# Four-layer transformer in one kernel: three output stores move to SyncE, the last layer's third tile is closed by column halves, and the second layer's first four weight slabs are multiplied together

### What is the reference?

```python
def rms_norm(x, g):
    xf = x.astype(jnp.float32)
    y = xf * lax.rsqrt(jnp.mean(xf * xf, axis=-1, keepdims=True) + EPS)
    return (y * g.astype(jnp.float32)).astype(x.dtype)

def chunked_gmlp(x, w_in, ln_g, ln_b, w_s, b_s, w_out):
    b, s, _ = x.shape
    nc = s // GMLP_CHUNK
    u, v = jnp.split(jax.nn.gelu(x @ w_in), 2, axis=-1)
    v = layer_norm(v, ln_g, ln_b).reshape(b, nc, GMLP_CHUNK, GMLP_GROUPS, GMLP_GROUP_DIM)
    causal = jnp.tril(jnp.ones((GMLP_CHUNK, GMLP_CHUNK), dtype=bool))
    ws = jnp.where(causal, w_s, jnp.zeros_like(w_s))
    mixed = jnp.einsum('gts,bnsgc->bntgc', ws, v) + b_s.T[:, :, None]
    return (u * mixed.reshape(b, s, GMLP_WIDTH)) @ w_out

def conv_ffn(x, w_up, conv_w, conv_b, w_down):
    h = x @ w_up
    ch = h.shape[-1]
    h = lax.conv_general_dilated(h, conv_w[:, None, :], window_strides=(1,), padding=((CONV_WIDTH - 1, 0),),
                                 dimension_numbers=('NWC', 'WIO', 'NWC'), feature_group_count=ch) + conv_b
    gate, val = jnp.split(h, 2, axis=-1)
    return (jax.nn.silu(gate) * val) @ w_down

# reference, per layer i
h = rms_norm(x, pre_mix)
m = mixer(h)                     # kind i % 3
x = x + rms_norm(m, post_mix)
x = x + rms_norm(conv_ffn(rms_norm(x, pre_ffn), *ffns[i]), post_ffn)
```

### Which lines change?

It makes four edits. The stores of output tiles 0, 1 and 2 are issued by SyncE after its last weight load, no longer by ScalarE between its other work. The third tile (tile 2) of the last layer is finished by column halves on TensorE, ScalarE and VectorE, as the seam into layer 2 does it. At the seam into layer 2, VectorE splits slab n+2 behind the halves of tile 2 and no longer ahead of them. In layer 1 the first four slabs are multiplied together: one matmul of 512 columns in place of two of 256, a tile of tokens at a time, begun when slab n+3 is split; the Gelu behind it goes by tiles.

```diff
-        HALVED = [2 * L for L in range(1, DEPTH) if KINDS[L] == 2]
+        HALVED = [2 * L for L in range(1, DEPTH) if KINDS[L] == 2] + [2 * DEPTH]
...
+            for t in range(TT - 1):
+                sp.wait_ge(x_new, TT * (2 * DEPTH - 1) + t + 1)
+                sp.dma_start(out[0, toks(t), :], x[:, t, :]).then_inc(out_done, 16)
             sp.wait_ge(x_new, TT * 2 * DEPTH + 1)
...
-                def store(t):
-                    sc.wait_ge(x_new, TT * (k - 1) + t + 1)
-                    sc.dma_start(out[0, toks(t), :], x[:, t, :]).then_inc(out_done, 16)
...
             def gmlp_in(L):
                 n = BASE[L]
-                for p in range(4):
+                for t in range(TT):
+                    if t < TT - 1:
+                        sc.wait_ge(in_mm, t + 1)
+                    else:
+                        sc.wait_ge(w_used, n + EARLY)
+                    sc.activation(vbuf[:, t, 0:SEQ], ps[:, t, :], ACT.Gelu_apprx_tanh).then_inc(v_ev, 1)
+                    split_hi(n + t + AHEAD)
+                for p in range(2, 4):
                     sc.wait_ge(w_used, n + 2 * p + 2)
...
                 if not pre:
                     root_post(1)
-                    store(0)
                     second(5)
-                    store(1)
                     for j in range(6, STEPS):
                         second(j)
                         pa(j)
-                    root_post(2)
-                    store(2)
+                    root_halves(2)
                     last_tile()
...
# VectorE, last layer
-                    y(2)
-                    add(2)
+                    halves(2)
                     last_tile()
...
# VectorE, the seams
                 split_early(n + 1)
-                split_early(n + 2)
                 if KINDS[L + 1] == 2:
                     halves(2)
+                    split_early(n + 2)
                     split_early(n + 3)
...
                 else:
+                    split_early(n + 2)
                     y(2)
                     add(2)
                     y(3)
...
+            def norms_and_four(k, n):
+
+                four = flat_act_r.rearrange("p (g q d) -> p g q d", g=3, q=4)
+
+                def tile(t):
+                    pe.wait_ge(h_made, TT * k + t + 1)
+                    o = ps[:, t, :].rearrange("p (g s c) -> p g s c", g=2, s=2)
+                    for q in range(KT):
+                        cols = slice(q * P, (q + 1) * P)
+                        hi, lo = h_hi[:, q, toks(t)], h_lo[:, q, toks(t)]
+                        whi, wlo = four[:, 0:3:2, 0:2, cols], four[:, 0:3:2, 2:4, cols]
+                        pe.matmul(o, hi, whi, start=q == 0, stop=False)
+                        pe.matmul(o, hi, wlo, start=False, stop=False)
+                        last = pe.matmul(o, lo, whi, start=False, stop=q == KT - 1)
+                    if t < TT - 1:
+                        last.then_inc(in_mm, 1)
+                    else:
+                        last.then_inc(w_used, EARLY)
+
+                pe.wait_ge(early_lo, early_made(n + 3))
+                tile(0)
+                transposes(k, 2)
+                tile(1)
+                transposes(k, 3)
+                tile(2)
+                tile(3)
...
                 if L + 1 < DEPTH and KINDS[L + 1] == 2:
                     norms_and_latents(2 * L + 2, BASE[L + 1])
+                elif L + 1 < DEPTH and KINDS[L + 1] == 1:
+                    norms_and_four(2 * L + 2, BASE[L + 1])
```

More of the change, by code:

```diff
@@ L283, in build @@
         isc_causal = sem("isc_causal")
-        kvp_mm = sem("kvp_mm")
+        in_mm = sem("in_mm")
         kvp_ev = sem("kvp_ev")
@@ L305, in build @@
         EARLY = 4
-        HALVED = [2 * L for L in range(1, DEPTH) if KINDS[L] == 2]
+        HALVED = [2 * L for L in range(1, DEPTH) if KINDS[L] == 2] + [2 * DEPTH]
         SQUARES = TT + 2 * TT * (2 * DEPTH - 1) + TT - 1 + len(HALVED)
         def half_squares(k):
-            return TT + 2 * TT * (k - 1) + 4 + HALVED.index(k)
+            return TT + 2 * TT * (k - 1) + (4 if k < 2 * DEPTH else 2) + HALVED.index(k)
         EARLY_TILES = {}
@@ L995, in last_tile @@
                     sc.dma_start(out[0, toks(t), 0:SEQ], x[:, t, 0:SEQ]).then_inc(out_done, 16)
-                return root_post, root_pre, hi, store, last_tile, root_halves
+                return root_post, root_pre, hi, last_tile, root_halves
             def norms(k, n):
-                root_post, root_pre, hi, store, last_tile, root_halves = norm_steps(k, n)
+                root_post, root_pre, hi, last_tile, root_halves = norm_steps(k, n)
                 if k == 0:
@@ L1247, in dsa_in @@
                     else:
-                        sc.wait_ge(kvp_mm, o // 8 * 7 + o % 8 + 1)
+                        sc.wait_ge(in_mm, TT - 1 + o // 8 * 7 + o % 8 + 1)
                     dst = act[:, K_AT + o, :] if o < 8 else vbuf[:, (o - 8) // 2, (o % 2) * SEQ:(o % 2 + 1) * SEQ]
@@ L1891, in gmlp_in @@
                     split_lo(n + 2 * p + 1 + AHEAD)
-                ve.wait_ge(v_ev, 4)
+                ve.wait_ge(v_ev, TT + 2)
                 for t in range(TT):
@@ L2836, in gmlp_in @@
                 for p in range(2, 4):
-                    pe.wait_ge(v_ev, p - 1)
+                    pe.wait_ge(v_ev, 2 * p - 2)
                     forward_pair(n + 2 * p, 2 * (p % 2))
@@ L2840, in gmlp_in @@
                     if g in (0, 2):
-                        pe.wait_ge(v_ev, 3 + g // 2)
+                        pe.wait_ge(v_ev, TT + 1 + g // 2)
                     if g >= 4:
@@ L2898, in dsa_in @@
                         last = pe.matmul(ps[:, o % 4, :], lhs, rhs, start=q == 0, stop=q == 2)
-                    last.then_inc(w_used if m == 7 else kvp_mm, 1)
+                    last.then_inc(w_used if m == 7 else in_mm, 1)
                 for m in range(1, PAIRS - 1):
```

### What does the profiler show before the change?

How to read it: one execution, slowest core, us unless ns; L and a number is a source line. 1 busy time by engine, 2 the same in 40 slices (tenths; PEclk the granted TensorE clock), 3 DMA queues, 4 the chain that set the end, 5 groups by cost and what they waited for, 6 DMA issues and landing times.

```text
span 2042.7 us, 33466 instructions
## 1 busy us (share of the span) xinstructions
PE 2026.8 (99%) x12732; PEld 1755.1 (86%) x12732; DVE 1646.1 (81%) x2581; ACT 1114.1 (55%) x1857; POOL 415.8 (20%) x454
## 2 busy tenths in 40 slices
PE   9999999999999999999999999999999999999998
PEld 8889998888988899888877898998888889998886
DVE  6668888899367988899798669888997668988897
ACT  5755555457325555546656555455565755545455
POOL 1520322210000222210045402213100520321210
PEclk9999999999999999999999999999999999999999
DMA  8133234494432222467421122324674132234383
GB/s 291 64 104 124 94 114 148 128 259 156 145 134 73 84 102 104 146 207 235 155 73 42 63 83 93 114 93 155 204 229 155 64 104 83 93 114 145 119 258 119
DMA packets 78539, 269.09 MB, mean 132 GB/s; under 512 B 8960, under 2 KB 13184, under 8 KB 78000
## 3 DMA queue, kind: packets, MB, share of 16 engines
q1 hardware_dynamic: 58752, 213.10, 30.8%
q10 hardware_dynamic: 12464, 37.12, 5.1%
q0 software_dynamic: 7168, 16.78, 3.7%
HBM read 256.43 MB, written 14.73 MB: 133 GB/s over the span
## 4 chain that ended last, share of the span: by engine, by line
PE 90%; DVE 6%; DMA 2%; ACT 1%; issue 0%; ACTq 0%; SPq 0%; DVEq 0%
PE ps L2407 12%; PE ps L2408 12%; PE ps L2409 12%; PE ps L2592 6%; PE ps L2919 5%; PE ps L2921 5%; PE ps L2920 5%; PE ps L2961 4%; PE ps L2963 4%; PE ps L2962 4%; PE ps L2479 2%; PE ps L2435 2%; PE ps L2436 2%; PE ps L2437 2%; DMA raw<-slabs 2%; DVE w_lo L1583 1%
## 5 line engine op out<-in xcount | busy, mean ns | idle before, releaser
L2407 PE MATMUL ps<-h_hi,w_hi 128*128 128x512 f32 (+1 forms) x1104 | 433.3, 392 | 0.0
L2408 PE MATMUL ps<-h_lo,w_hi 128*128 128x512 f32 (+1 forms) x1104 | 429.6, 389 | 0.0
L2409 PE MATMUL ps<-h_hi,w_lo 128*128 128x512 f32 (+1 forms) x1104 | 429.0, 389 | 0.0
L1583 DVE TENSOR_TENSOR w_lo<-raw,w_hi 128x1024 fp32r<-128x1024 f32 x300 | 374.2, 1255 | 43.9 <-ACT w_hi L888 40.4
L888 ACT ACTIVATE w_hi<-raw 128x1024 fp32r<-128x1024 f32 x312 | 326.1, 1053 | 133.3 <-DVE raw L2231 74.3
L828 POOL TENSOR_TENSOR bias<-act 128x256 f32<-128x256 f32 x40 | 68.5, 1713 | 941.0 <-DVE act L2126 510.0
L2407 PEld LDWEIGHTS ps<-h_hi,w_hi 128*128 128x128 f32 x1104 | 207.5, 188 | 43.8 <-issue 4.0
L2409 PEld LDWEIGHTS ps<-h_hi,w_lo 128*128 128x128 f32 x1104 | 207.2, 188 | 43.4
L2408 PEld LDWEIGHTS ps<-h_lo,w_hi 128*128 128x128 f32 x1104 | 207.6, 188 | 39.1
L1265 ACT ACTIVATE work<-ps,conv_sb 128x512 f32<-128x512 f32 x120 | 92.9, 774 | 159.8 <-PE ps L2409 130.4
L2961 PE MATMUL ps<-w_hi,h_hi 128*128 128x512 f32 x408 | 159.6, 391 | 1.1 <-DVE w_lo L1583 0.7
(11 more groups left out here) (358 smaller groups left out, 5041.1 us busy)
## 6 DMA issues: line engine op xcount, KB each, us to landing
raw<-slabs SPq DMA_DIRECT2D x368, 512.0 KB, 4.2
act<-slabs POOLq DMA_DIRECT2D x64, 256.0 KB, 5.5
bias<-slabs SPq DMA_DIRECT2D x16, 512.0 KB, 5.8
x_dram<-x ACTq DMA_DIRECT2D x16, 512.0 KB, 4.4
x<-x_dram ACTq DMA_DIRECT2D x16, 512.0 KB, 4.5
act<-slabs SPq DMA_DIRECT2D x12, 512.0 KB, 5.1
bias_dram<-bias_rows ACTq DMA_DIRECT2D x2, 2048.0 KB, 12.8
g_post<-gains ACTq DMA_DIRECT2D x8, 512.0 KB, 5.5
```

Of the source, the lines that this page charges most:

```text
L1583: ve.tensor_tensor(w_lo[:, c % RING, :], raw[:, raw_slot(c), :], w_hi[:, c % RING, :].bitcast(f32), ALU.subtract).then_inc(lo_made, 1)
L2407: pe.matmul(ps[:, bank, cols], hi, h_hi[:, k, cols], start=k == 0, stop=False)
L2408: pe.matmul(ps[:, bank, cols], hi, h_lo[:, k, cols], start=False, stop=False)
L2409: last = pe.matmul(ps[:, bank, cols], lo, h_hi[:, k, cols], start=False, stop=k == KT - 1)
```

### How fast was the old version?

| | |
|---|---|
| time, median of 3 | 2046.16 us |
| the profiled execution's own time | 2044.47 us |
| its span | 2042.7 us |
| PE busy | 2026.8 us (99%) |
| DVE busy | 1646.1 us (81%) |
| ACT busy | 1114.1 us (55%) |
| PE in the chain that ended last | 90% |

### What happened to the run time?

The edit hardly moved the run time (+0.16%).

The changed kernel takes 2050.29 us (median of 21 runs, 2046.77 to 2055.3), the kernel before 2047.15 us in the runs beside it (21 runs, 2044.71 to 2050.88). The ratio is 1.0016 with a 95% interval of 1.001 to 1.0022: some 3.3 us more (2.0 to 4.5), a small loss that is clear of noise.

What follows compares the result with a forecast made beforehand. The prediction took TensorE, busy for 99% of the span, to bound the kernel. Its terms, 5.4 + 1 - 2.7 - 0.5 = +3.2 us, gave 2049.4 us, range 2046.8 to 2051.8.

Steps and rivals of the forecast that it cites:

- The wait for the fourth slab: Seam into layer 1: TensorE idle 7 us until VectorE makes slab n+3's lo part; a loss of 5.4 us.
- The clock after the pause: Layer 1's opening: idleness may bring back the slow start, half rate for some 4 us, costing 2; about even, counted 1.
- The wide matmuls: Seam into layer 1: 192 narrow matmuls (23.0 us) become 96 wide ones (21.8 us), a small gain.
- The end: Kernel's end: last add about 2.4 us sooner, perhaps 0.3 us of TensorE's waits gone; 2.7 us given back.
- The reordered split at the seam into layer 2: Seam into layer 2: frees part of a 1.4 us wait, a gain of 0.5 us.

### Why was the prediction right or wrong?

The main cause of the measured outcome, 3.3 us more (2.0 to 4.5), is the new opening of layer 1: it needs all four slabs before its first matmul, and TensorE, which bounds the kernel, stands idle for 7.0 us where it had work before. The seam, counted from TensorE's last matmul of layer 0 to its first matmul with the fifth slab, went from 25.6 to 33.3 us. With slab n+3 (the fourth) split ahead of the norms, and the wide matmuls kept, it took 25.2 us and the kernel was 0.22% faster than before (0.13 to 0.31); with only the opening put back to two pairs of slabs, the kernel was 0.14% faster (0.05 to 0.23).

- **The direction and the time.** The prediction was 2049.4 us with a sum of +3.2 us, and a change within 0.2% as the likeliest. The ratio gives +3.3 us. The terms did not hold as well as their sum: one was too small by 1.3 us, others were off by less, and read from the two traces they add up to more than was forecast. That the time came out so close is in part luck.
- **The wait for the fourth slab (+5.4 us).** Held. It was read from VectorE's written order: slab n+3 is split behind two post-norms and a pre-norm. With small matmuls that kept TensorE busy through the pause, so that only the wait is left, the seam was 5.4 us longer than before (31.0 against 25.6).
- **The clock after the pause (+1 us, half of 2).** This is the term that was mis-sized. A slow restart was held for an even chance; the trace shows the granted clock at 0.50 from 510 to 516 us, and the first twelve wide matmuls start over 4.9 us (0.59 us and then ten times 0.43), where eleven distances of 0.23 make 2.5. That is 2.3 to 2.4 us lost, and keeping TensorE busy won 2.3 back. The mean granted clock of a whole execution says that it was no single case: it was 0.997 or 0.998 in all 21 runs of the changed kernel, and 1.0 in ten and 0.999 in one of the 11 with TensorE kept busy. The hint was in the profile of before: TensorE's first 36 small matmuls take 0.11 us each and later ones about half. The Trainium skill, page "TensorE: Matmul & The Clock Gate", part 1 on the clock gate, says that the throttled clock is the default and that activity releases it, and gives 426.7 ns from start to start at 512 columns on the slow clock; the 0.43 us here agrees.
- **The wide matmuls (1.2 us, counted inside the 5.4).** Held: 0.227 us apart for 512 columns against 2 x 0.12, 1.3 us over the 96. In the kernel with the early split they were worth it, though 1.15 us went into a wait for the pre-norm of tile 2.
- **The end (-2.7 us).** Nearly held. The prediction put 2.4 us of it behind TensorE's last matmul, though the figures that it gave for ScalarE's squares (from 2036.55 to 2034.4) make only 2.2, and 0.3 on TensorE's waits. Measured were 2.7 behind the last matmul (8.6 us became 5.9) and the 0.3, so 3.0 in all. With the stores moved alone it was 7.3 us, so stores and halves share it about equally. In the kernel before, ScalarE stood 3.32 us at the store of tile 2, until the data was there; with the stores on SyncE it squared the last tile 0.4 us after TensorE's last matmul, but then waited 1.03 us for VectorE, which was still at work on tile 2.
- **The reordered split at the seam into layer 2 (-0.5 us).** Too high: TensorE's wait there went from 1.38 to 1.27 us. A pause of VectorE of 0.41 us behind the halves went away, and one of 0.29 us between the two halves came, as no split filled the time until ScalarE's second square was there.
- **What stays open.** From the end of layer 0 to the end of the span the two traces differ by 8.0 - 3.4 = 4.6 us (7.7 at the seam, -3.0 at the end, -0.1 at layer 2), a little above the measured interval of 2.0 to 4.5. The traces are of one execution each, and how long the slow stretch lasts in other executions is known only through the mean clock.

### What carries over to other kernels?

Before merging several operands into one wider instruction, look at when the last of them is ready, not only at the instruction's price: here 1.3 us of cheaper matmuls brought a pause of 7.0 us, and moving the split of one slab forward (1.2 us on VectorE) undid it. When a pause opens on TensorE, price the slow matmuls behind it too. At the end of a kernel, read which engine is held by a store it issues in order, and what else would hold the last tile once the store is gone.

### What did the runs show of the hardware that was not expected?

- The granted clock fell inside one pause of 7.0 us in a kernel in which TensorE is otherwise busy for 99% of the span: it was 1.00 until 508 us, a mean of 0.93 from 508 to 510, and 0.50 from 510 to 516. With 112 matmuls of 128 columns in the pause (6.43 us of work), and 0.7 us of idleness left, it did not fall.
- At the opening of the kernel the pace and the listed clock disagree. The first matmuls run at half the later pace (0.11 us each), yet the granted clock is listed as 1.00 there (first row: the kernel before). In the profiled execution of the changed kernel the half pace lasted beyond 10 us, where the kernel before was fast from 8 us on with the same matmuls, and the column says 1.00 again (second row). That the slow clock makes this pace too is a reading of the pace; no run here shows it apart.

```profile
2.00:4.00 2.00, 1.59 (x16) 1.59 (x17) 0.00 (x0) 1.23 (x2) 0.36 (x2) 1.00 0.82 265
...
10.00:12.00 2.00, 2.00 (x16) 2.00 (x15) 1.82 (x2) 0.81 (x2) 0.00 (x0) 1.00 1.04 420
```
